# Loading one weight in halves, and regrouping TensorE's branches over the block kinds of a mixture-of-experts layer

### What does this kernel compute?

```python
def reference(x, positions, mem, ...):
    h = layer_norm(x, ln_in_g, ln_in_b)
    for l in range(DEPTH):                       # DEPTH = 1
        mix = hybrid_mixer(h, positions, w_in[l], ...)   # proj = h @ w_in, (1024, 1184)
        h = layer_norm(ALPHA * h + mix, ln1_g[l], ln1_b[l])
        xat = memory_cross_attention(h, mem, w_mq[l], w_mk[l], w_mv[l], w_mo[l])
        h = layer_norm(ALPHA * h + xat, ln2_g[l], ln2_b[l])
        ffn = hierarchical_moe(h, w_group[l], ..., w_gate_up[l], w_down[l])
        h = layer_norm(ALPHA * h + ffn, ln3_g[l], ln3_b[l])
    return h

def memory_cross_attention(h, mem, w_mq, w_mk, w_mv, w_mo):
    k = (mem @ w_mk).reshape(B, M, MEM_HEADS, MEM_HEAD_DIM)   # w_mk (1024, 512)
    ...

def expert_block(args):                          # a block of up to 128 rows of one expert
    xb, e = args
    gate, up = jnp.split(xb @ w_gate_up[e], 2, axis=-1)       # w_gate_up[e] (1024, 1024)
    return (jax.nn.silu(gate) * up) @ w_down[e]               # w_down[e] (512, 1024)
```

### What does the change do?

- w_mk is loaded in two halves of 256 columns with a semaphore each, and each pass over two heads waits for its own.
- The four loads of w_in signal three semaphores; TensorE waits for the first ahead of column block 0, for the second ahead of block 3 and for the third ahead of the narrow key and value columns.
- In gate_up, and in the same way in turn_act and down, the blocks for LOW_QUARTER and WHOLE move into one outer branch that stands ahead of THIRD_QUARTER and LOW_HALF; before, WHOLE stood between these two and LOW_QUARTER last.
- In the loop the kind of item i + 1 is read ahead of turn_act of item i and handed on to the next step; before, every step read the kinds of i and of i + 1.

```diff
@@ -300,8 +300,8 @@
 
         ld_ident, ld_gb1, ld_gb2, ld_wup, ld_pos, ld_small = (sem(n) for n in (
             "ld_ident", "ld_gb1", "ld_gb2", "ld_wup", "ld_pos", "ld_small"))
-        ld_mem, ld_mk, ld_mv, ld_win, ld_alibi, ld_late = (sem(n) for n in (
-            "ld_mem", "ld_mk", "ld_mv", "ld_win", "ld_alibi", "ld_late"))
+        ld_mem, ld_mv, ld_alibi, ld_late = (sem(n) for n in ("ld_mem", "ld_mv", "ld_alibi", "ld_late"))
+        ld_mk, ld_win = [sem(f"ld_mk{i}") for i in range(2)], [sem(f"ld_win{i}") for i in range(3)]
         ld_x = [sem(f"ld_x{s}") for s in range(4)]
         ld_h0 = [sem(f"ld_h0_{s}") for s in range(4)]
         st_h0 = [sem(f"st_h0_{s}") for s in range(4)]
@@ -394,7 +394,9 @@
         @block.sync
         def _(sp):
             sp.dma_start(mem_sb[:, :, :], a["mem"].rearrange("(t p) d -> p t d", p=P)).then_inc(ld_mem, 16)
-            sp.dma_start(w_mk[:, :, :], ktile(a["w_mk"])).then_inc(ld_mk, 16)
+            for i in range(2):
+                cols = slice(i * 2 * MEM_DIM, (i + 1) * 2 * MEM_DIM)
+                sp.dma_start(w_mk[:, :, cols], ktile(a["w_mk"])[:, :, cols]).then_inc(ld_mk[i], 16)
             for j in range(2):
                 sp.dma_start(hring[:, j, :], a["x"][j * P:(j + 1) * P, :]).then_inc(ld_x[j], 16)
             sp.dma_start(w_mv[:, :, :], ktile(a["w_mv"])).then_inc(ld_mv, 16)
@@ -402,8 +404,8 @@
                 sp.dma_start(hring[:, j, :], a["x"][j * P:(j + 1) * P, :]).then_inc(ld_x[j], 16)
             w_src = ktile(a["w_in"])
             kr = Q_LORA + KV_LORA
-            for dst, src, n in ((0, 0, kr), (C_QS, kr + ROPE, 640), (C_KR, kr, ROPE), (C_KR + ROPE, kr + ROPE + 640, P)):
-                sp.dma_start(w_in[:, :, dst:dst + n], w_src[:, :, src:src + n]).then_inc(ld_win, 16)
+            for part, dst, src, n in ((0, 0, 0, kr), (1, C_QS, kr + ROPE, 640), (2, C_KR, kr, ROPE), (2, C_KR + ROPE, kr + ROPE + 640, P)):
+                sp.dma_start(w_in[:, :, dst:dst + n], w_src[:, :, src:src + n]).then_inc(ld_win[part], 16)
             sp.dma_start(wuq[:, :, :, :], a["w_uq"].rearrange("(k p) (h n) -> p k h n", p=P, n=QK)).then_inc(ld_wup, 16)
             for t in range(2):
                 sp.dma_start(wukv[:, t, :, :], a["w_ukv"].rearrange("p (h t n) -> p t h n", t=2, n=NOPE)[:, t, :, :]).then_inc(ld_wup, 16)
@@ -1307,10 +1309,10 @@
             for t in range(2):
                 for c in range(2):
                     transposes(("mem", t, c), [mem_sb[:, t, (4 * c + i) * P:(4 * c + i + 1) * P] for i in range(4)])
-            pe.wait_ge(ld_mk, 16)
             for b in range(2):
                 pe.wait_ge(t_free[b], 2)
             for i in range(2):
+                pe.wait_ge(ld_mk[i], 16)
                 for hh in range(2):
                     h = 2 * i + hh
                     for k in range(KC):
@@ -1355,11 +1357,13 @@
                 for c in range(2):
                     n = CHUNK_NO["x", 4 * hf + 3, c]
                     pe.wait_ge(t_free[n % 2], n // 2 + 1)
-                if hf == 0:
-                    pe.wait_ge(ld_win, 64)
                 cols = slice(hf * HALF, (hf + 1) * HALF)
                 for c in range(8):
                     i = hf * 8 + c
+                    if i == 0:
+                        pe.wait_ge(ld_win[0], 16)
+                    if i == 3:
+                        pe.wait_ge(ld_win[1], 16)
                     if i < 4:
                         pe.wait_ge(mem_free, i + 1)
                     else:
@@ -1371,6 +1375,8 @@
                         squares()
                     if hf and c >= 6:
                         spread_rms(c - 6)
+                if hf == 0:
+                    pe.wait_ge(ld_win[2], 32)
                 for j in range(4 * hf, 4 * hf + 4):
                     if j >= 2:
                         pe.wait_ge(kv_free, j - 1)
@@ -1676,17 +1682,21 @@
                                      w_gu[w][:, k, 2 * g * P:2 * (g + 1) * P], start=(k == 0), stop=(k == KC - 1))
                     return ins
 
+                with pe.If((kind & (LOW_QUARTER | WHOLE)) > 0):
+                    with pe.If((kind & LOW_QUARTER) > 0):
+                        ready()
+                        quarter(0).then_inc(gu_full, 1)
+                    with pe.If((kind & WHOLE) > 0):
+                        ready()
+                        for k in range(KC):
+                            if k == 4:
+                                pe.wait_ge(gu_loaded[w][1], w_count * 16)
+                            for c in range(2):
+                                ins = mm(bank(2 + c), xgT[s][:, k, :], w_gu[w][:, k, c * 512:(c + 1) * 512], start=(k == 0), stop=(k == KC - 1))
+                        ins.then_inc(gu_full, 1)
                 with pe.If((kind & THIRD_QUARTER) > 0):
                     ready()
                     quarter(HALF_P)
-                with pe.If((kind & WHOLE) > 0):
-                    ready()
-                    for k in range(KC):
-                        if k == 4:
-                            pe.wait_ge(gu_loaded[w][1], w_count * 16)
-                        for c in range(2):
-                            ins = mm(bank(2 + c), xgT[s][:, k, :], w_gu[w][:, k, c * 512:(c + 1) * 512], start=(k == 0), stop=(k == KC - 1))
-                    ins.then_inc(gu_full, 1)
                 with pe.If((kind & LOW_HALF) > 0):
                     ready()
                     for k in range(KC):
@@ -1696,9 +1706,6 @@
                             ins = mm(bank(2 + c)[c * HALF_P:(c + 1) * HALF_P, :], xgT[s][:, k, 0:HALF_P], w_gu[w][:, k, c * 512:(c + 1) * 512],
                                      start=(k == 0), stop=(k == KC - 1))
                     ins.then_inc(gu_full, 1)
-                with pe.If((kind & LOW_QUARTER) > 0):
-                    ready()
-                    quarter(0).then_inc(gu_full, 1)
 
             def turn_act(s, i, kind):
                 def ready():
...
@@ -1776,22 +1785,22 @@
             pe.wait_ge(items_ready, 1)
             n_items = pe.value_load(n_items_t[0:1, 0:1], min_val=N_EXP, max_val=MAX_ITEMS)
 
-            def step(r, t):
+            def step(r, t, kind):
                 i, s, w = r * 6 + (t + 2), t % 2, (t + 2) % 3
-                kind = kind_of(i)
+                next_kind = kind_of(i + 1)
                 turn_act(s, i, kind)
                 with pe.If(i + 1 < n_items):
-                    gate_up(1 - s, (w + 1) % 3, r * 3 + ((t + 3) // 2 + 1), r * 2 + ((t + 3) // 3 + 1), kind_of(i + 1))
+                    gate_up(1 - s, (w + 1) % 3, r * 3 + ((t + 3) // 2 + 1), r * 2 + ((t + 3) // 3 + 1), next_kind)
                     with pe.If(i + 2 < n_items):
                         turn_x(s, r * 3 + ((t + 4) // 2 + 1))
                 down(s, w, i, r * 2 + ((t + 2) // 3 + 1), kind)
                 if t < 5:
                     with pe.If(i + 1 < n_items):
-                        step(r, t + 1)
+                        step(r, t + 1, next_kind)
 
             with pe.Fori(0, MAX_ITEMS // 6) as r:
                 with pe.If(r * 6 + 2 < n_items):
-                    step(r, 0)
+                    step(r, 0, kind_of(r * 6 + 2))
 
             for t in range(NT):
                 pe.wait_ge(ld_pair[t], 16)
```

More of the change, by code:

```diff
@@ L1711, in quarter @@
                     return ins
+                with pe.If((kind & (LOW_QUARTER | WHOLE)) > 0):
+                    with pe.If((kind & LOW_QUARTER) > 0):
+                        ready()
+                        quarter().then_inc(aT_full, 1)
+                    with pe.If((kind & WHOLE) > 0):
+                        ready()
+                        for k in range(4):
+                            ins = T(psM[:, k * P:(k + 1) * P], act[s][:, k * P:(k + 1) * P], ident[:, :])
+                        ins.then_inc(aT_full, 1)
                 with pe.If((kind & THIRD_QUARTER) > 0):
@@ L1715, in turn_act @@
                     quarter()
[L1716 to L1720, removed]
                 with pe.If((kind & LOW_HALF) > 0):
@@ L1725, in turn_act @@
                     ins.then_inc(aT_full, 1)
-                with pe.If((kind & LOW_QUARTER) > 0):
-                    ready()
-                    quarter().then_inc(aT_full, 1)
             def down(s, w, i, w_count, kind):
@@ L1742, in quarter @@
                     return ins
+                with pe.If((kind & (LOW_QUARTER | WHOLE)) > 0):
+                    with pe.If((kind & LOW_QUARTER) > 0):
+                        ready()
+                        quarter().then_inc(y_full, 2)
+                    with pe.If((kind & WHOLE) > 0):
+                        ready()
+                        for c in range(2):
+                            for k in range(4):
+                                ins = mm(bank(4 + c), actT[s][:, k * P:(k + 1) * P], w_dn[w][:, k, c * 512:(c + 1) * 512], start=(k == 0), stop=(k == 3))
+                            ins.then_inc(y_full, 1)
                 with pe.If((kind & THIRD_QUARTER) > 0):
@@ L1746, in down @@
                     quarter()
```

(3 more changed lines are left out.)

### Where does the old version spend its time?

The page is one execution under the profiler, slowest core; times in us unless marked ns, Lnnn a source line. Parts: engine busy times, 40 slices in busy tenths (PEclk is TensorE's granted clock), DMA queues, the critical chain, the costliest instruction groups (busy, mean ns, idle before and its releaser), DMA issues.

```text
span 1480.0 us, 21805 instructions
## 1 busy us (share of the span) xinstructions
PE 1286.2 (87%) x7660; PEld 726.3 (49%) x7661; DVE 497.4 (34%) x1006; ACT 307.3 (21%) x747; POOL 169.1 (11%) x200
## 2 busy tenths in 40 slices
PE   7999999999998999999986989989967667879845
PEld 5455557677765566666853443333323232334312
DVE  4450027656662233444562321212111101111217
ACT  1111136554451111111210101101101111111002
POOL 1140000000000000000011011101111101111006
PEclk9999999999999999999996989989988878989958
DMA  9601040000035000000365689989989999999464
GB/s 361 199 14 57 0 80 1 1 1 2 1 100 186 0 15 29 29 29 29 122 233 229 248 315 395 408 326 393 390 307 402 406 358 380 380 350 404 177 246 166
DMA packets 88599, 287.58 MB, mean 194 GB/s; under 512 B 16256, under 2 KB 18688, under 8 KB 87424
## 3 DMA queue, kind: packets, MB, share of 16 engines
q1 hardware_dynamic: 78512, 267.35, 47.7%
q0 software_dynamic: 9504, 16.80, 3.1%
q10 hardware_dynamic: 432, 1.11, 0.2%
HBM read 271.34 MB, written 29.88 MB: 204 GB/s over the span
## 4 chain that ended last, share of the span: by engine, by line
PE 81%; issue 10%; DVE 5%; DMA 2%; ACT 1%; POOL 0%; POOLq 0%; DVEq 0%; SPq 0%
PE psS L1696 13%; PE psS L1532 11%; PE psS L1368 8%; PE psS L1757 6%; PE psS L1675 6%; PE psS L1423 4%; PE psM L1614 4%; PE psT L1454 3%; PE psS L1740 3%; PE psT L1658 2%; PE psS L1688 2%; PE psT L1298 2%; PE psM L1480 2%; PE psS L1410 2%; PE psS L1317 1%
## 5 line engine op out<-in xcount | busy, mean ns | idle before, releaser
L1696 PE MATMUL psS<-w_gu,xgT 128*64 128x512 f32 x832 | 197.2, 629 | 26.7 <-issue 26.7
L1696 PEld LDWEIGHTS psS<-w_gu,xgT 128*64 128x64 f32 x832 | 61.7, 145 | 146.8 <-issue 146.8
L559 POOL TENSOR_TENSOR rstd<-var,neghalf 128x1 f32<-128x1 f32 x32 | 40.8, 1273 | 671.4 <-DVE var L894 642.3
L1532 PE MATMUL psS<-w_o,yT 128*128 128x512 f32 x256 | 113.8, 600 | 3.5 <-DMA w_o<-in_w_o 3.5
L1368 PE MATMUL psS<-hT,w_in_sb 128*128 128x512 f32 x256 | 113.8, 606 | 1.5 <-ACT hT L679 1.5
L1675 PE MATMUL psS<-w_gu,xgT 128*32 128x256 f32 x1152 | 82.3, 442 | 24.0 <-issue 24.0
L1757 PE MATMUL psS<-w_dn,actT 128*64 128x512 f32 x416 | 95.0, 598 | 0.0
L1368 PEld LDWEIGHTS psS<-hT,w_in_sb 128*128 128x128 f32 x256 | 49.5, 195 | 63.2 <-issue 61.3
L1532 PEld LDWEIGHTS psS<-w_o,yT 128*128 128x128 f32 x256 | 48.4, 193 | 60.4 <-issue 60.3
L1423 PE MATMUL psS<-kcat,qcat 128*128 128x512 f32 (+3 forms) x192 | 71.6, 499 | 0.0
L1675 PEld LDWEIGHTS psS<-w_gu,xgT 128*32 128x32 f32 x1152 | 41.8, 126 | 58.4 <-issue 42.6
(11 more groups left out here) (302 smaller groups left out, 1764.7 us busy)
## 6 DMA issues: line engine op xcount, KB each, us to landing
w_gu<-in_w_gate_up SPq DMA_DIRECT2D x66, 2048.0 KB, 21.2
w_dn<-in_w_down SPq DMA_DIRECT2D x33, 2048.0 KB, 12.9
h_scratch<-hring SPq DMA_DIRECT2D x16, 512.0 KB, 3.1
pair<-expert_rows_scratch SPq DMA_DIRECT2D x8, 1024.0 KB, 11.8
hring<-h_scratch SPq DMA_DIRECT2D x12, 512.0 KB, 3.8
hring<-in_x SPq DMA_DIRECT2D x8, 512.0 KB, 8.1
w_in_sb<-in_w_in SPq DMA_DIRECT2D x1, 2560.0 KB, 20.5
w_mk_sb<-in_w_mk SPq DMA_DIRECT2D x1, 2048.0 KB, 13.2
```

What stands on the lines that cost most here:

```text
L559: nc.gpsimd.tensor_tensor(rstd[:, n:n + 1], var[:, n:n + 1], neghalf[:, 0:1], ALU.pow).then_inc(rstd_ready, 1)
L1532: ins = mm(bank(4 + c), stationary(k), weights(k, slice(c * 512, (c + 1) * 512)), start=(k == 0), stop=(k == steps - 1))
L1696: ins = mm(bank(2 + c)[c * HALF_P:(c + 1) * HALF_P, :], xgT[s][:, k, 0:HALF_P], w_gu[w][:, k, c * 512:(c + 1) * 512], start=(k == 0), stop ...
```

### What were the times without the change?

| | |
|---|---|
| time, median of 3 | 1481.34 us |
| the profiled execution's own time | 1481.85 us |
| its span | 1480.0 us |
| TensorE busy (matmuls) | 1286.2 us, 87% |
| VectorE, ScalarE, GpSimd busy | 497.4, 307.3, 169.1 us |
| chain that ended last, by engine | TensorE 81%, issue 10%, VectorE 5%, DMA 2% |
| instruction queues q8 and q14 | 151 packets, 2.32 MB |
| matmuls of gate and up: LOW_HALF (L1696), quarters (L1675), WHOLE (L1688) | 832, 1152, 32 in the span |

### What was expected?

TensorE was taken to set the pace at the head, with DMA and TensorE nearly balanced in the expert stage; 1481.3 - 3.5 - 4.5 + 1 = 1474 us, range 1462 to 1490.

### What happened to the run time?

The kernel now needs 1.9% more time.

The changed kernel took 1504.37 us, median of 4 runs (1501.51 to 1507.7), beside 1479.64 us for the kernel before: a ratio of 1.019, with a 95% interval of 1.016 to 1.0221. It became slower by about 28 us (1.9% of 1479.64). The two medians alone differ by 24.7 us, 1.7%, which lies inside the interval; the recorded ratios are used from here on.

What follows compares the result with a forecast made beforehand.

Steps and rivals of the forecast that it cites:

- the one on the common items: Expert stage: common items leap over both rare blocks at once; set against the rare items' saving at +1 us together.
- the strongest way to the other side: Expert stage: gap grows with code leapt over, 0.7 us in 26 common items, 18 us, ending near 1491; slower 0.21.
- The saving for the rare items: Expert stage: the quarter block comes ahead of the others, which may save a little more; no separate size given.
- The early read of the kind: Between act transposes and gate_up: 0.3 us saved in each of 30 items, -9 us, half given back to DMA: -4.5 us.
- The head: Start of the kernel: the first half of w_mk lands earlier and shortens TensorE's 4.61 us wait, -3.5 us.
- Nothing catches the gain: Head: second half of w_mk and w_in are needed late enough that the 3.5 us gain is kept.

### Why was the prediction wrong?

The main cause of the slowdown is the order in which the blocks of code now stand. A common item that has only the half block leaps over both rare blocks and the third quarter, 320 instructions in a row in place of 192, and TensorE then stands still for 3 to 6 us before gate and up in 11 of 13 such items, where it mostly stood 1.2 to 2.1 us; in sum 49.3 us instead of 26.7. Another 21 us came in behind gate and up, ahead of the transposes of rows and of the products by w_dn (31.2 against 9.8 us). With the regrouped branches alone the kernel took 1520.72 us, a ratio of 1.0301; with only the order of the blocks changed and no outer branch at all it took 1527.4 us, 1.0347. With the old order and the outer branch added it took 1490.67 us, 1.01.

**The step that failed** is the one on the common items. The prediction said that "the common ones now jump over both rare blocks in one exposed leap", weighed this against a saving for the rare items, and set the sum of both at +1 us. The regrouping measured about +44 us. It named the mechanism as the strongest way to the other side, but priced it at 0.7 us in each of 26 items, 18 us. That price came from a difference of gaps, 1.58 against 0.49 us, as if the cost grew evenly with the code that is leapt over. It does not: in the changed kernel the items with a third quarter leap 192 instructions and start without a gap in 8 of 13 cases, and those that leap 320 pay 3 to 6 us. With the regrouped branches alone, where the kind is still read late, only 4 of these 13 start without a gap and four wait over 3 us. The cost comes in lumps, little in one item and some 3 us in the next, and the longer leap pays the lump more often. The trace of before held the number that was missing. There four of the five rare quarter items, which leapt over 256 instructions to reach their block, waited 2.4 to 5.2 us.

**The saving for the rare items** was a saving only at their own block. A quarter item waited 2.4 to 4.8 us less ahead of gate and up, and then leapt over 256 instructions behind it: the transposes that follow waited 3.4 to 5.6 us in three of these items, and the products by w_dn waited some 4 us in three. Before, no transposes of rows in this stage had a gap ahead of them.

**A second term was missing altogether**: a stall makes the matmuls after it slower. A half block took 9.64 us after a gap of 4.95 us and 7.09 us after one of 1.25 us. The granted clock was 0.73 and 1.00 while they ran. In the whole stage TensorE was idle for 14.5 us more and busy for 10.4 us more, for the same matmuls. The Trainium skill, "TensorE: Matmul & The Clock Gate", Part 1, describes a clock gate that gives the array either 1.2 or 2.4 GHz by how busy it has lately been; the granted clock of 0.73 in the block behind the gap of 4.95 us agrees.

**The early read of the kind** was put at -9 us, half of it given back to the DMA, -4.5 us. With this part alone the kernel took 1461.94 us, ratio 0.9904, which is -14 us. The step as predicted came out nearly to size: ahead of gate and up the idle time that nothing visible ends fell by 9.9 us, and TensorE began to wait for w_gu, 6.8 us in sum, so two thirds were given back and not half. That leaves some 3 us. The larger part was not foreseen: the gaps at the head of each pass of the loop fell from 41.4 to 32.1 us in sum, 9.3 us. The side of this term was forecast; most of its size has another source, and why these gaps shrank was not tried.

**The head** was put at -3.5 us. The projection by w_mk started 2.74 us earlier in the changed kernel and nothing downstream was late; the wait shrank by 2.84 us (4.61 to 1.77), close to its price. With the head alone the kernel took 1473.11 us, ratio 0.9989 (0.9969 to 1.0009), which is not told apart from no change, nor from the 3.5 us. In the changed kernel's profile the lead had grown to 5.7 us at 735 us and was nearly gone at the start of the expert stage, with a granted clock of 0.71 against 1.00 from 750 to 770 us. That is no effect of the earlier start as far as the runs show: with only the order of the blocks changed, and the head of before, the clock there was 0.66, and with the new head and the rare branch moved behind the common blocks the expert stage began 6.04 us earlier. "Nothing catches the gain" looked only at waits; the rate of the matmuls moves this point of the kernel by several us from one profile to the next, and that is more than the gain.

The parts agree with the whole: the head alone, the early read alone and the regrouped branches alone give 0.9989 x 0.9904 x 1.0301 = 1.0191, and the change measured 1.019 (1.016 to 1.0221).

**What the stall is.** Each long gap ahead of gate and up in the changed kernel is put down to "issue", with no semaphore and no load of data behind it, and swapping code that does not run brings it about. The queue that carries instructions shows what TensorE waits for. In all 50 gaps of 2.9 us and more that stand ahead of half-only items in the eight profiled kernels (before, changed, and six that change parts of it), a packet of 16,384 bytes landed inside the gap, and TensorE went on 1.4 to 2.7 us later; of the 50 gaps below 2.3 us only two had one. So the long gaps are waiting for code. This rests on the match in time: the profile does not say for which engine a packet is, and no run took the fetch away. It is not more code that is fetched, 98 packets in the stage before and 97 after, but code that comes too late. The Trainium skill, "Runtime: NRT & Kernel Launch", section Instruction fetch mechanics, says that the sequencer fetches code in 16 KiB blocks of 256 instructions in order, and that a taken branch to a target outside the current window of two blocks stalls until the block has come. Three things here agree: the packets of 16,384 bytes; in the changed kernel leaps of 256 and 320 instructions are followed by some 3 us and more in 14 of 18 items, and leaps of 192 in none of 13 (2.0 to 2.6 us in three); and with the outer branch added in the old order, a small shift of the code raised the gap of one step in six from 1.3 to 1.9 us up to 3.6 to 4.1 us. One thing does not fit by distance alone: with the rare branch moved behind the common blocks, four leaps over 128 instructions left 3.0 to 3.5 us. By that rule the blocks of gate and up should lie so that the common path never leaps a block's length at once.

What stays open: moving the rare branch behind the common blocks in the changed kernel gave 1484.12 us, better than the changed kernel by 20 us but slower than the early read alone by about 22 us. The leap came out ahead of w_dn and in longer gaps at the head of the loop (48.9 against 32.1 us in sum), and four half-only items that leapt over 128 instructions only still waited 3.0 to 3.5 us; how much of this is distance and how much the place of the code was not separated. Nor was it tried in which of the three functions the order costs most, why the first gap of a pass shrank with nearly every edit, or why the clock falls near 750 us in some executions.

### What carries over to other kernels?

In a stream with runtime branches the code that is not run has a price, which lies in how much of it stands in a row ahead of the code that is. Before moving blocks, add up for each kind of item the instructions leapt over between two pieces of running code, and look in the trace for a kind that already leaps as far: its "issue" gap is the price. A gap in which an instruction packet lands, some 2 us before the engine goes on, is one of this kind. Putting two rare blocks under one branch brought nothing that could be told from noise here (ratios 1.0301 and 1.0347 with overlapping intervals), and the longer leap cost up to 6 us; spread them so that running code stands between them, or shrink them, and count for each stall also the slower matmuls behind it.

### What did the runs show of the hardware?

- A long gap ahead of a half block (2.9 us and more, 50 in eight kernels) always had a 16,384-byte packet of the instruction queue landing in it, 1.4 to 2.7 us before TensorE went on. These packets took about 1 us each.
- In the kernel before, the first gap in five of the six passes of the loop is 7.1 to 10.2 us and the first pass has 2.6 us, in sum 41.4 us; no semaphore or load ends them. When the kind is read once they are 3.6 to 6.6 us, in sum 32.1. They are as large as any leap.
- A leap mostly cost either little or some 3 us and more. Leaps of 320 instructions left 3 to 6 us in 11 of 13 half-only items of the changed kernel, and the other two got away with 0.85 and 1.25 us. Leaps of 192 left 3 us and more in 3 of 13 half-only items before, and leaps of 128 in 4 of 13 with the rare branch last.
- The same 32 matmuls of a half block took 7.1 us after most gaps below 2 us and 8.5 to 10.0 us after most of the longer ones.
- The granted clock from 750 to 770 us was 1.00, 1.00, 0.94, 0.69 and 0.66 in the five profiled kernels with the head of before, and 0.87, 0.76 and 0.71 in the three with the new head: the stretch varies by itself, so one profile of each says nothing on the head.
